# Mixture-of-experts trunk: return sums grouped in twos, and a gather that leaves out empty slots

**Trace summary.** One profiled execution on the slowest core, in us unless ns is written; L12 is line 12 of the kernel. 1 busy time (PEld: TensorE's weight loads), 2 busy tenths in 40 slices (PEclk: granted clock), 3 DMA queues, 4 the chain that ended last, 5 costly groups with the idle time before them and its releaser, 6 DMA issues. The chain is left out here.

```text
span 1767.1 us, 19591 instructions
## 1 busy us (share of the span) xinstructions
PE 1583.7 (90%) x7628; PEld 886.7 (50%) x7628; DVE 758.1 (43%) x1426; ACT 414.7 (23%) x770; POOL 44.5 (3%) x48
## 2 busy tenths in 40 slices
PE   3989999759999999999858999996599999999994
PEld 2768888553333333333246797876333333333331
DVE  3364335332434343434445634462244444444434
ACT  3523434211111111111235244342011111111112
POOL 1000000000000000000000000000000000000000
PEclk9979999859999999999989899997599999999998
DMA  6211111199999999999541121014999999999992
GB/s 214 90 36 50 58 48 48 25 411 386 421 420 421 420 421 420 421 421 421 211 156 50 37 72 50 34 48 178 383 422 421 421 420 421 421 421 420 421 421 111
DMA packets 89958, 472.33 MB, mean 267 GB/s; under 512 B 12288, under 2 KB 25088, under 8 KB 40576
## 3 DMA queue, kind: packets, MB, share of 16 engines
q1 hardware_dynamic: 85248, 454.19, 63.4%
q0 software_dynamic: 4608, 16.78, 2.4%
HBM read 464.65 MB, written 6.29 MB: 266 GB/s over the span
## 5 line engine op out<-in xcount | busy, mean ns | idle before, releaser
L1323 PE MATMUL pz<-e_raw,xs 128*64 128x512 f32 x2048 | 494.2, 605 | 7.4 <-DMA e_raw<-in_expert_w_up 4.6
L1475 DVE TENSOR_TENSOR x<-x,side 128x512 f32<-128x512 f32 x256 | 175.3, 687 | 217.3 <-PE side L1357 216.4
L1323 PEld LDWEIGHTS pz<-e_raw,xs 128*64 128x64 f32 x2048 | 131.7, 137 | 247.5 <-issue 239.7
L1338 PE MATMUL pz<-e_raw,hs 128*64 128x512 f32 x1024 | 248.6, 608 | 6.2 <-DVE hs L1462 6.2
L792 DVE TENSOR_TENSOR w_lo<-raw,w_hi 128x384 fp32r<-128x384 f32 (+1 forms) x160 | 95.4, 610 | 185.6 <-ACT w_hi L641 185.3
L437 PE MATMUL pz<-w_hi,a_hi 128*128 128x384 f32 (+1 forms) x448 | 166.4, 371 | 4.2 <-ACT arena L688 2.2
L1425 ACT ACTIVATE act_g<-pz 64x512 f32<-64x512 f32 x64 | 37.7, 589 | 564.1 <-PE pz L1323 564.1
L1491 DVE SCALAR_TENSOR_TENSOR y_lo<-pz,weight_of,y_hi 64x512 fp32r<-64x512 f32 x128 | 96.0, 750 | 161.1 <-ACT y_hi L1433 159.0
L437 PE MATMUL pz<-w_hi,a_lo 128*128 128x384 f32 (+1 forms) x448 | 161.2, 360 | 0.0
L437 PE MATMUL pz<-w_lo,a_hi 128*128 128x384 f32 (+1 forms) x448 | 161.1, 360 | 0.0
L1433 ACT ACTIVATE y_hi<-pz,weight_of 64x512 fp32r<-64x512 f32 x128 | 87.3, 682 | 293.7 <-PE pz L1338 292.1
(11 more groups left out here) (222 smaller groups left out, 1476.2 us busy)
## 6 DMA issues: line engine op xcount, KB each, us to landing
e_raw<-in_expert_w_gate SPq DMA_DIRECT2D x128, 1024.0 KB, 25.2
e_raw<-in_expert_w_up SPq DMA_DIRECT2D x128, 1024.0 KB, 26.2
e_raw<-in_expert_w_down SPq DMA_DIRECT2D x128, 1024.0 KB, 26.8
raw<-in_w_in SPq DMA_DIRECT2D x12, 1536.0 KB, 6.7
raw<-in_w_in SPq DMA_DIRECT2D x4, 2048.0 KB, 12.6
raw<-in_w_out SPq DMA_DIRECT2D x4, 2048.0 KB, 8.5
h_rows<-h SPq DMA_DIRECT2D x8, 512.0 KB, 12.5
x<-in_x SPq DMA_DIRECT2D x1, 2048.0 KB, 7.8
```

The lines of the kernel that those rows point to most:

```text
L1323: last = pe.matmul(gu[e_par][CAP * w:CAP * w + CAP, :], xs[:, kt, CAP * e_par:CAP * e_par + CAP], source[w][:, 512 * k:512 * k + 512], sta ...
L1338: last = pe.matmul(yp[CAP * c:CAP * c + CAP, :], hs[:, f, :], source[:, D * k + 512 * c:D * k + 512 * c + 512], start=(f == 0), stop=(f == ...
L1475: dve.tensor_tensor(to, to, sums[i % 2][:], ALU.add).then_inc(sem["combined"], 1)
```

**Old kernel.**

| What | Value |
|---|---|
| Time, three runs | 1774.91 us median (1766.26 to 1777.61) |
| Profiled execution | 1768.94 us, span 1767.1 us |
| PE (TensorE) busy | 1583.7 us, 90% |
| DVE (VectorE) busy / ACT (ScalarE) busy | 758.1 us, 43% / 414.7 us, 23% |
| Window 1320 to 1700 us: PE busy, granted clock, DMA share, rate | 377.81 of 380 us, 1.00, 1.01, 421 GB/s |
| From one transpose of `xg` to that of the next pair | 1401.57 to 1430.99 us: 29.42 us |
| Issue to landing of weight pieces, median | 19.6 us (window 1330:1360), 28.1 us (1500:1530) |
| TensorE's wait for `e_raw` at the gate and up products | 4.6 us in all |
| Sixteen products in a row (1411.82 to 1415.30 us) | 3.48 us |
| Second layer: last 8 sums in the experts' loop, last transfers, last down product | sums 1722 to 1731, transfers end near 1729, down starts 1737.22 us |

**Task.**

```python
def hier_moe(h, w_group, w_expert, w_gate, w_up, w_down):
    ...
    # eid: the two experts of each token, inside its top group; gates: their weights
    def expert_block(args):
        xb, e = args
        hb = jax.nn.silu(xb @ w_gate[e]) * (xb @ w_up[e])
        return hb @ w_down[e]
    ys = lax.map(expert_block, (xs, blk_exp)).reshape(P, D)
    ys = ys * slot_w[:, None].astype(ys.dtype)
    out = jnp.zeros((T + 1, D), ys.dtype).at[slot_tok].add(ys)[:T]

for l in range(DEPTH):
    x = x + jnp.concatenate([ya, yb, yc], axis=-1) @ w_out[l]   # the mixers
    h = rmsnorm(x, norm_ffn[l])
    x = x + hier_moe(h, router_group[l], router_expert[l], expert_w_gate[l],
                     expert_w_up[l], expert_w_down[l])
```

**Modification.** The sums are no longer threaded between single weight products. They come in twos behind each half of the gate/up and of the down products, so that of the eight sums of a pair the last four come behind the two halves of down. ScalarE's write of `y_hi` for an even expert now waits for the eight sums that read the same buffer. In the gather, token numbers start at 1 in the table, so that an empty slot gives -1; its index becomes 4095, past the last row, and the indirect DMA leaves such rows out. `xg` is cleared once, by GpSimd, at the start of the stage. The index takes two more dependent operations of VectorE.

```diff
-    put("token", i[:, None] + P * np.arange(TT)[None, :])
+    put("token", 1 + i[:, None] + P * np.arange(TT)[None, :])
...
                 pool.indirect_dma_start(xg[:], None, T["h_dram"],
-                                        bass.IndirectOffsetOnAxis(ap=idx[:, pair:pair + 1], axis=0)
-                                        ).then_inc(sem["gathered"], 16)
-
+                                        bass.IndirectOffsetOnAxis(ap=idx[:, pair:pair + 1], axis=0),
+                                        bounds_check=S - 1, oob_is_err=False).then_inc(sem["gathered"], 16)
+
+            pool.memset(xg[:], 0.0).then_inc(sem["rows_cleared"], 1)
+            pool.wait_ge(sem["rows_cleared"], 1)
             pool.wait_ge(sem["idx_ready"], 1)
...
-                    for q, i in adds[k:k + 1]:
-                        send_back(q, i)
...
+                def send(*pieces):
+                    for i in pieces if done is not None else ():
+                        send_back(done, i)
+
                 if b % 2:
                     pe.wait_ge(sem["xs_ready"], q)
-                gate_up_half(b + 1, 0, skip + adds[0:2])
+                gate_up_half(b + 1, 0)
+                send(0, 1)
                 turn_hidden(b)
-                gate_up_half(b + 1, 1, adds[2:6])
+                gate_up_half(b + 1, 1)
+                send(2, 3)
...
-                down_half(b, 0, adds[6:8])
+                down_half(b, 0)
+                send(4, 5)
                 down_half(b, 1)
+                send(6, 7)
...
                 unit_done(act, b, "down", 1)
+                if b % 2 == 0 and b >= 2:
+
+                    act.wait_ge(sem["summed"], 8 * ((b - 2) // 2) + 8)
...
                 if done is not None:
-                    for i in range(2, 6):
-                        add(done, i)
+                    add(done, 2)
+                    add(done, 3)
...
                 if done is not None:
-                    add(done, 6)
-                    add(done, 7)
+                    for i in range(4, 8):
+                        add(done, i)
...
-            dve.tensor_copy(idx[0:CAP, :], pairs[0:CAP, 0, :])
-            dve.tensor_copy(idx[CAP:P, :], pairs[CAP:P, 1, :]).then_inc(sem["idx_ready"], 1)
-            dve.tensor_copy(token_of[0:CAP, :], pairs[0:CAP, 0, :])
-            dve.tensor_copy(token_of[CAP:P, :], pairs[CAP:P, 1, :])
+            dve.tensor_scalar(token_of[0:CAP, :], pairs[0:CAP, 0, :], -1.0, None, ALU.add)
+            link(dve.tensor_scalar(token_of[CAP:P, :], pairs[CAP:P, 1, :], -1.0, None, ALU.add))
+            link(dve.tensor_scalar(empty[:], token_of[:], 0.0, float(NO_ROW), ALU.is_lt, ALU.mult))
+            dve.tensor_tensor(idx[:], token_of[:], empty[:], ALU.add).then_inc(sem["idx_ready"], 1)
```

More of the change, by code:

```diff
@@ L41 @@
 MAX_ROUNDS = S // CAP
+NO_ROW = 4096
 LEVELS = 7
@@ L1271, in expert_block @@
         token_of = sb("token_of", [PAIRS])
+        empty = sb("empty", [PAIRS])
         weight_of = sb("weight_of", [NE])
@@ L1314, in landed, with gate_up_half @@
                 return raw[:, n % SLOTS, :]
-            def gate_up_half(e, half, adds=()):
+            def gate_up_half(e, half):
                 e_par = e % 2
@@ L1328, in gate_up_half, with down_half @@
                         last.then_inc(sem["used"], 1)
-                    for q, i in adds[k:k + 1]:
-                        send_back(q, i)
-            def down_half(e, half, adds=()):
+            def down_half(e, half):
                 source = landed(PIECE_AT[(e, 2, half)])
@@ L1342, in down_half @@
                         last.then_inc(sem["used"], 1)
-                    for q, i in adds[k:k + 1]:
-                        send_back(q, i)
             def send_back(q, i):
-                if i is None:
-                    return
                 if i == 0:
@@ L1378, in body @@
             def body(b, q=None, done=None):
-                adds = [(done, i) for i in range(8)] if done is not None else []
-                skip = [(None, None)] * 2
+                def send(*pieces):
+                    for i in pieces if done is not None else ():
+                        send_back(done, i)
                 if b % 2:
                     pe.wait_ge(sem["xs_ready"], q)
-                gate_up_half(b + 1, 0, skip + adds[0:2])
+                gate_up_half(b + 1, 0)
+                send(0, 1)
                 turn_hidden(b)
-                gate_up_half(b + 1, 1, adds[2:6])
+                gate_up_half(b + 1, 1)
+                send(2, 3)
                 if b % 2 == 0 and q is not None:
@@ L1537, in _ @@
             norm_inverse(dve, T, sem)
-EXPERT_SEMS = (["used", "idx_ready", "xg_turned", "gathered", "xs_ready", "hit_ready", "tokens_found",
+EXPERT_SEMS = (["used", "idx_ready", "rows_cleared", "xg_turned", "gathered", "xs_ready", "hit_ready", "tokens_found",
                 "silu_done", "hid_ready", "hid_turned", "hs_ready", "y_hi_ready", "y_lo_ready", "back_ready",
```

**Effect.** Faster: a run takes 0.69% less time than it did.

The changed kernel takes 1764.15 us (median of 20 runs, 1753.27 to 1774.1) against 1777.4 us for the kernel before (20 runs): ratio 0.9931, 95% interval 0.9913 to 0.9949. By the ratio that is 0.7% or 12.3 us faster, a little under half of what was forecast (the two medians lie 13.3 us apart). The profiled execution took 1761.77 us, span 1759.9 us.

A forecast was written before the change was run, and what follows sets the result against it. In the expert stage the transfers, not TensorE, were taken to set the end. Saving 21 us on the gather and 7 us at stage ends, less 1 us of added work, made 27 us: 1748 us, range 1735 to 1764.

The forecast's parts named there:

- TensorE's saving of 43 us, mostly off the path: Expert stage: each join of two sums saves TensorE 0.36 us, 43 us in all, mostly hidden by waits for weights.
- 21 us of transfer time, all on the path: Expert stage gather: 1,024 of a layer's 2,048 slots are filled, so half its transfer time goes, 21 us, all shortening the run.
- 7 us at the ends of the stages: After each layer's last piece lands: fewer switches let the last down product start some 3.5 us sooner, 7 us.
- 1 us for memset and index chain: Expert stage: clearing the buffer and the longer index computation were to cost about 1 us in all.
- The way to the other side: Expert stage: skipped rows still cost descriptors, and TensorE, waiting for weights, clocks lower and ends stages late: about 1785 us.

**Why the prediction was wrong.**

The forecast was 1748 us (1735 to 1764), about 27 us faster; measured were 1764.15 us, just above that range, and a gain of 12.3 us. The direction was right, and so was the view that the transfers set the end and that most of TensorE's saving does not reach the time. The terms of the sum were mis-sized: 21 + 7 - 1 = 27 us was forecast, and the profiled executions give 14.7 + 3.0 - 1.9 - 1.8 = 14.0 us, where the last term, a slower end behind the last down products, was not in the forecast.

**The main cause of the outcome.** In the expert stage two limits lay side by side: the weight transfers at 421 GB/s without a pause, and TensorE at 29.42 us a pair of experts with almost no gap. The transfers need longer for a pair (31.1 us in the trace, 32 us in the forecast), but 18 pieces loaded ahead gave TensorE a lead, and it was used up only in the last pairs of a layer (waits of 0.55, 1.48 and 0.18 us at 788, 819 and 849 us). The change relieves both, TensorE by 1.41 us a pair and the transfers by 0.6 us (to 30.5 us). With the sums in twos alone the kernel took 1.0004 times its time (0.9986 to 1.0022): TensorE needed 1.41 us less a pair, and its waits for weights rose from 4.6 to 31.5 us. With the rows left out of the gather alone it took 1.0016 times (0.9996 to 1.0037): counted from SyncE's first reissue of a weight slot, the last piece landed 7.3 and 7.7 us sooner in the two layers, but TensorE reached its last down products 11.1 and 11.4 us after that landing instead of 6.6 us. Only both together gave 0.9931. The gain is in the main that of the smaller relief, the transfers': 7.3 and 7.4 us in the two layers.

**TensorE's saving of 43 us, mostly off the path: right.** Its size was right (1.41 us a pair against 1.44 us forecast), and most of it did not reach the time: from SyncE's first reissue to the last down products the two layers got 17.7 us shorter together. The waits for weights took 15 us of it, as forecast (from 4.6 to 19.6 us). The rest, which the forecast did not name here, went to the clock. After five of its waits, of 2.3 to 2.4 us each, the clock drops to its lower level (1.2 GHz) for 3.4 us, and sixteen products take 5.35 us instead of 3.65 us:

```profile
814.35 5.35 PE L1327 MATMUL pz<-e_raw,xs 128*64 128x512 f32 x16 [2.27 <-DMA e_raw<-in_expert_w_up]
```

From the first reissue to the last down products 10.2 and 6.6 us of TensorE's work ran at that level in the two layers, against none before, so it was busy some 15 and 17 us less and not 15 x 1.41 = 21 us. Half of that low time, 8.4 us, is what it cost, by estimate. The saving has a use all the same, which the forecast did not name: without it nothing of the transfers' gain would have been seen.

**21 us of transfer time, all on the path: the first term that was mis-sized.** From the first reissue to the landing of the last piece the two layers got 7.3 + 7.4 = 14.7 us shorter. The share of the gather's queue went from 2.4% of 1767.1 us to 1.3% of 1759.9 us, which is 42 - 23 = 19 us and not 21 us; the 2048 skipped rows, still packets of 9.5 ns, are 1.2 us of the difference. And two of the 16 gathers of a layer run before SyncE can reissue the first weight slot, when the engines are about to idle (share 0.07 in one window of 2 us before, and 0.04 and 0.00 in two after). The other 14 of 16 leave 17 us of the 19. The packet times inside the two stretches fell by just that, 8.3 and 8.5 us. The last 2 us are lost where the engines finish less together: in the 2 us up to the last landing of layer 1 their share was 0.28 before and is 0.05 now. This last part is a reading of the windows and was not tried alone. Fewer rows on the fullest engine did not bring it back: with the upper slots mirrored (80 and 73 rows instead of 92 and 96) the stretch was 448.1 and 448.8 us, against 448.5 us in both layers.

**7 us at the ends of the stages: the second.** The last down products came 1.5 us a layer sooner after the landing of the last piece (5.1 us for 6.6 us), 3.0 us and not 7 us. The forecast gave 3.5 us a layer without working it out; at 0.36 us a join that would take ten joins. In the trace the last weights that hold TensorE up are those of the first gate and up half of the last expert (in layer 1 it starts them at 844.14 us, and they landed at 844.01 us). From there on TensorE's own chain runs through, and that got shorter only by its four joins. The timeline of the second layer, after:

```profile
1709.04 3.65 PE L1327 MATMUL pz<-e_raw,xs 128*64 128x512 f32 x16 [1.90 <-DMA e_raw<-in_expert_w_up]
...
1714.37 3.65 PE L1327 MATMUL pz<-e_raw,xs 128*64 128x512 f32 x16
...
1728.90 5.35 PE L1340 MATMUL pz<-e_raw,hs 128*64 128x512 f32 x16 [3.14 <-DVE hs L1469]
...
1736.80 0.52 PE L1355 MATMUL side<-y_hi,back 128*128 128x512 f32 x1 [2.55 <-DVE y_lo L1498]
1737.11 0.63 PE L1355 MATMUL side<-y_lo,back 128*128 128x512 f32 x1
1737.54 0.63 PE L1355 MATMUL side<-y_hi,back 128*128 128x512 f32 x1
```

From 1709.04 to 1728.90 us are 19.86 us; before, from 1715.85 to 1737.22 us, 21.37 us:

```profile
1715.85 2.80 PE L1323 MATMUL pz<-e_raw,xs 128*64 128x512 f32 x12 [0.18 <-DMA e_raw<-in_expert_w_up]
...
1737.22 5.21 PE L1338 MATMUL pz<-e_raw,hs 128*64 128x512 f32 x16 [3.09 <-DVE hs L1462]
```

The 1.5 us are the joins.

**A slower end behind the last down products: not in the sum.** There 0.7 and 1.1 us are given back. Part of the sums follow each other at 0.43 us, at the lower clock level (the granted clock from the last down products to the end of the stage is 0.81 and 0.80 in the two layers, and 0.90 in both before), while before they ran at 0.23 us. In both kernels TensorE had just stood idle for 3.1 us ahead of the down products. What makes the clock differ stays open: that the new waits cause it was not tried, and the kernels of the experiments show 15.9 to 18.4 us for this part, with no order that follows their waits.

**1 us for memset and index chain: the third.** The first product starts 0.87 us later in layer 1 and 0.53 us in layer 2, counted from VectorE's first operation of the stage (`hit`): 0.41 us by the two linked operations, and some 0.6 us because GpSimd issues the gather 0.94 us after the index is ready instead of 0.28 us (layer 1), less what the smaller gather lands sooner. The memset itself ends long before (386.0 us, gather at 392.0 us). In layer 1 the clock rose later in addition (granted clock of 406 to 408 us 0.50, where it was 1.00 before), so that SyncE's first reissue came 1.8 us later, 25.1 us after `hit` instead of 23.2 us; in layer 2 it came 0.03 us later. Together that is 1.9 us.

**The way to the other side.** It had skipped rows costing as much as others, and a lower clock making TensorE late at each stage's end. Skipped rows cost next to nothing (9.5 ns for 165 ns). The granted clock does dip after waits, and a dip costs 1.7 us, more than a pair's saving of 1.41 us; but it came at most in every second pair, TensorE still waited for weights 19.6 us in all, and it reached the last expert's weights 0.13 us after they had landed in layer 1 and 1.9 us before in layer 2. A stretch almost as long as before (455.8 and 455.9 us) does appear if most filled rows are dealt to half of the engines: 454.7 and 455.0 us, and a ratio of 1.0004.

**What to carry to other kernels.**

When two engines are both busy without a pause, a saving on one alone may show nothing; judge a change by the smaller of the two reliefs, and try each half alone before calling it useless. Count a saving of transfer time only over the stretch in which the queues really stay full, and take the end of a stage from the last weights that hold the compute engine up. If a gather leaves rows out, look at which DMA engines keep the others.

**What the runs showed that was not expected.**

- A gather that leaves out rows can gain nothing with exactly the same bytes. With the filled rows of each expert in partitions 0 to 15 and 32 to 47 first, the share of the DMA engines stood at 0.52 and 0.51 in two windows of 4 us near the end of layer 1 (852 to 860 us), and the kernel took 0.9996 times its time before, against 0.9931 with the rows in order. Every weight piece needs all engines: the Trainium skill, "DMA: Bandwidth & Descriptors", section "Why a DMA increments its semaphore by 16 and not by 1", says that the engines of a transfer finish independently and only the full count means that all has landed; the windows with half of the engines busy agree.
- Between two milder orders the rows on the fullest engine made no difference: with the rows of the fullest engine at 92 and 96, or at 80 and 73 of 128, the time from the first reissue to the landing of the last piece was 448.5 / 448.5 and 448.1 / 448.8 us. With the third quarter of each expert's slots reversed (again 92 and 96 rows) it was 450.2 / 450.0 us, which the number of rows does not account for.
- The first gather of layer 1 is issued 0.94 us after the index is ready in the kernel with the bounds check and the memset, and 0.28 us in the one without them; which of the two does it was not tried. The later gathers take 0.99 us of GpSimd for 0.94 us.
